# A decoder step's window-cache copies, moved from the channel mixer to the gate stage and issued in natural shape

### What does this kernel compute?

```python
z = einsum('ntd,de->nte', rmsnorm(x), w_in)            # all branches and the gates read z
gates = sigmoid(z[..., OFF_G:].reshape(N, T, 4, 2048))
merged = sum(gates[:, :, b] * (o_b @ p_b) for b in (a, b, c, d))
x = x + rmsnorm(merged @ w_o)
y = gelu(gate) * val            # gate, val = conv(rmsnorm(x) @ w_up), w_up is 2048 x 11264
x = x + rmsnorm(y @ w_down)     # w_down is 5632 x 2048
# the sampled sequences' window caches, W rows of 2 KB each (k and v, 2 heads, 128 floats):
new_buf = concatenate([buf, stack([k, v], 2)], 1)[:, W + T - new_len:]
```

### Which lines change?

The copies leave the channel mixer: `window_copies` and the argument `n` go, and the loop over rounds 2 to 8 and that over 9 and 10 become one. Instead each of the 16 pairs (i, b) of the gate stage issues one DMA right after its sigmoid. Two sequences belong to a pass i: b = 0 copies group 1 of both in one DMA (2032 KB), b = 1 and b = 2 copy group 2 of one sequence each (2048 KB), b = 3 copies group 0 of both (496 KB). Source and destination go to the DMA in their natural shape, without the cut into 16 rows. SyncE's last wait counts 16 DMAs in place of 24.

```diff
-        sp.wait_ge(copied, 3 * NB * 16)
+        sp.wait_ge(copied, 16 * 16)
...
                 e.activation(sig[:, :, :], ps[:, 0:4, 0:TOK], ACT.Sigmoid).then_inc(sig_ready, 1)
+
+                g, n0, nb = ((1, 0, 2), (2, 0, 1), (2, 1, 1), (0, 0, 2))[b]
+                first = NT if g < 2 else 0
+                e.dma_start(o[9 + g][0, bass.ds(i * 2 + n0, nb), 0:WIN_LEN[g] - first],
+                            d[f"cache_win{g}"][0, bass.ds(i * 2 + n0, nb), first:WIN_LEN[g]]).then_inc(copied, 16)
                 hi(unit_no(U_MIX, 20, i, 5 * b + 6))
...
-        def window_copies(n):
-
-            for g in range(3):
-                first = NT if g < 2 else 0
-                dst, src = (a.rearrange("a l v h e -> a (l v h e)").rearrange("a (q f) -> q a f", q=16) for a in
-                            (o[9 + g][0, bass.ds(n, 1), 0:WIN_LEN[g] - first],
-                             d[f"cache_win{g}"][0, bass.ds(n, 1), first:WIN_LEN[g]]))
-                e.dma_start(dst, src).then_inc(copied, 16)
-
-        def ffn_round(i, n=None):
+        def ffn_round(i):
...
-            if n is not None:
-                window_copies(n)
...
-        ffn_round(1, 0)
-        with e.Fori(2, 9) as i:
-            ffn_round(i, i - 1)
-        with e.Fori(9, 11) as i:
+        ffn_round(1)
+        with e.Fori(2, 11) as i:
             ffn_round(i)
```

### What did one profiled run look like?

How to read it: one execution, slowest core, us unless ns; L and a number is a source line. 1 busy time by engine, 2 the same in 40 slices (tenths; PEclk the granted TensorE clock), 3 DMA queues, 4 the chain that set the end, 5 groups by cost and what they waited for, 6 DMA issues and landing times.

```text
span 2224.9 us, 36874 instructions
## 1 busy us (share of the span) xinstructions
PE 2098.1 (94%) x14921; PEld 1924.9 (87%) x14921; DVE 1114.1 (50%) x1108; ACT 773.2 (35%) x643; POOL 81.9 (4%) x172
## 2 busy tenths in 40 slices
PE   7999986799988999999999969999999999999995
PEld 5999984444448999999999959999999999999995
DVE  4333335445554434444443365566556655665664
ACT  4333332323333333333333323433333333333332
POOL 0000003000000000000000010100000000000001
PEclk9999996899999999999999989999999999999998
DMA  6555521477763544455446523666556646654432
GB/s 228 168 168 170 184 72 42 146 201 200 198 200 126 168 162 164 150 171 171 156 159 205 164 82 126 222 231 231 192 191 230 228 163 222 230 170 160 162 113 57
DMA packets 189733, 377.01 MB, mean 169 GB/s; under 512 B 9226, under 2 KB 34082, under 8 KB 188491
## 3 DMA queue, kind: packets, MB, share of 16 engines
q1 hardware_dynamic: 184300, 340.50, 47.8%
q10 hardware_dynamic: 5351, 35.31, 4.6%
HBM read 365.43 MB, written 37.66 MB: 181 GB/s over the span
## 4 chain that ended last, share of the span: by engine, by line
PE 90%; DVE 5%; ACT 2%; issue 1%; SPq 0%; ACTq 0%; DMA 0%; DVEq 0%
PE ps L1500 25%; PE ps L1502 25%; PE ps L1501 25%; PE ps L1482 4%; PE ps L1703 3%; PE ps L1488 1%; DVE m_T L1033 1%; PE ps L1806 1%; PE ps L1807 1%; PE ps L1818 1%; PE ps L1815 1%; PE ps L1821 0%; PE ps L1759 0%; PE ps L1651 0%; DVE w_lo L1016 0%
## 5 line engine op out<-in xcount | busy, mean ns | idle before, releaser
L1016 DVE TENSOR_TENSOR w_lo<-w_raw,w_hi 128x2048 fp32r<-128x2048 f32 (+1 forms) x272 | 614.7, 2261 | 785.1 <-ACT w_hi L704 785.1
L1500 PE MATMUL ps<-xn_hi,w_hi 128*128 128x288 f32 x3104 | 916.7, 295 | 27.9 <-DVE xn_lo L1039 13.8
L1502 PE MATMUL ps<-xn_hi,w_lo 128*128 128x288 f32 x3104 | 917.9, 296 | 0.0
L1501 PE MATMUL ps<-xn_lo,w_hi 128*128 128x288 f32 x3104 | 916.1, 295 | 0.0
L704 ACT ACTIVATE w_hi<-w_raw 128x2048 fp32r<-128x2048 f32 (+1 forms) x272 | 514.3, 1891 | 1041.6 <-PE ps L1502 1038.4
L1500 PEld LDWEIGHTS ps<-xn_hi,w_hi 128*128 128x128 f32 x3104 | 584.5, 188 | 32.3 <-DVE xn_lo L1039 15.4
L1502 PEld LDWEIGHTS ps<-xn_hi,w_lo 128*128 128x128 f32 x3104 | 584.4, 188 | 0.0
L1501 PEld LDWEIGHTS ps<-xn_lo,w_hi 128*128 128x128 f32 x3104 | 584.3, 188 | 0.0
L1500 PE MATMUL ps<-act_hi,w_hi 128*128 128x288 f32 x704 | 207.8, 295 | 2.8 <-DVE act_lo L1401 2.8
L1502 PE MATMUL ps<-act_hi,w_lo 128*128 128x288 f32 x704 | 208.5, 296 | 0.0
L1501 PE MATMUL ps<-act_lo,w_hi 128*128 128x288 f32 x704 | 208.0, 295 | 0.0
(11 more groups left out here) (274 smaller groups left out, 1684.7 us busy)
## 6 DMA issues: line engine op xcount, KB each, us to landing
w_raw<-in_w_in SPq DMA_DIRECT2D x104, 1024.0 KB, 5.0
w_raw<-in_w_up SPq DMA_DIRECT2D x88, 1024.0 KB, 5.1
w_raw<-in_w_down SPq DMA_DIRECT2D x44, 1024.0 KB, 5.1
kv<-in_cache_k SPq DMA_DIRECT2D x64, 256.0 KB, 2.9
kv<-in_cache_v SPq DMA_DIRECT2D x64, 256.0 KB, 2.9
w_raw<-in_w_o SPq DMA_DIRECT2D x16, 1024.0 KB, 5.1
kv<-in_cache_win SPq DMA_DIRECT2D x16, 512.0 KB, 6.5
out<-in_cache_win ACTq DMA_DIRECT2D x8, 1016.0 KB, 7.5
```

Source lines behind the costliest of these rows:

```text
L1016: e.tensor_tensor(w_lo[s][:, 0:k, 0:n], w_raw[slot][:, 0:k, 0:n], w_hi[s][:, 0:k, 0:n].bitcast(F32), ALU.subtract).then_inc(lo_ready, 1)
L1500: e.matmul(dst, w_hi[s][:, r, cols], x_hi[:, k0 + r, :], start=first and r == 0, stop=False)
L1501: e.matmul(dst, w_hi[s][:, r, cols], x_lo[:, k0 + r, :], start=False, stop=False)
L1502: mm = e.matmul(dst, w_lo[s][:, r, cols], x_hi[:, k0 + r, :], start=False, stop=last and r == k - 1)
```

### How fast was the old version?

| what | value |
|---|---|
| median of 3 runs | 2228.84 us (2226.7 to 2231.1) |
| the profiled execution | 2226.7 us, its span 2224.9 us |
| TensorE matmuls busy | 2098.1 us, 94% of the span |
| mean granted TensorE clock | 0.970 of full speed |
| DMA | 377.01 MB, mean 169 GB/s |
| SyncE's queue q1 / ScalarE's queue q10, share of 16 engines | 47.8% / 4.6% |
| one round of the channel mixer | 76.32 us |

### What did the forecast say?

TensorE's matmuls, busy 94% of the span, bound the kernel, losing time only when short of split weights. Four stalls, 4 x (22.2 + 1.9) = 96.4 us, on the 2228.8 us median gave 2325 us, range 2300 to 2365.

### Did it help?

The kernel now needs 3.9% more time.

The changed kernel takes 2317.31 us (median of 4 runs, 2314.57 to 2317.43), the kernel before 2229.97 us (2226.7 to 2234.4). The ratio is 1.0393, with a 95% interval of 1.0377 to 1.0408: 87.3 us slower, 3.9%. The forecast was 2325 us, in a range of 2300 to 2365.

What follows compares the result with a forecast made beforehand.

Steps and rivals of the forecast that it cites:

- Nothing to gain in the channel mixer: Channel mixer: two rounds last 76.32 us with or without copies, so removing them gives nothing; a gain had chance 0.02.
- Two engines for two sequences: Gate stage, b = 0 and 3: copies with outermost dimension 2 use 2 engines; for b = 0 each moves 1016 KB.
- 2.42 us a piece: b = 0 copy: each 63.5 KB piece takes an engine 2.42 us, with 16 pieces on each of two engines.
- rival of slow pieces: Two-engine copy: a pair of engines might pay 3.72 us a piece, making the time 2408 us; chance 0.04.
- One weight packet per piece: Copying engines: one weight packet, then a whole copy piece; a load needs 32 turns and lands after the entire copy.
- rival of longer turns: Copying engines: several weight packets pass per 64 KB piece, giving 2229 to about 2287 us; chance 0.05.
- The delay of p_b: Gate stage, weight load of unit 53 behind the b = 0 copy: lands 16 x 2.42 = 38.7 us late.
- The cover: Gate stage: unit 53's load could land 16.5 us later than now, at 731.4, and still be early enough for TensorE.
- the stall: TensorE in the gate stage: waits 38.7 - 16.5 = 22.2 us for unit 53, once in each of four passes.
- The clock: TensorE after each stall: restarts at half its clock and loses 1.9 us; 0 and twice that were the ends.
- b = 1, 2 and 3 at nothing: Gate stage, other copies: delays of at most 5.4 us (b = 1, 2) and 9.7 to 10.8 (b = 3), costing 0.
- the issues on ScalarE: ScalarE, after each sigmoid: an issue takes 0.53 us of its queue, taken as hidden at 0; 11 us at most.

Runs made afterwards that it cites:

- gate_sixteen: Changed kernel with the two-sequence copies (b = 0 and b = 3) laid out with a 16-fold outermost dimension; 2230.66 us, ratio 0.9999.
- gate_four: Changed kernel with the b = 0 copy issued as two DMAs, one per sequence, each handed over in 4 rows; 2231.29 us, ratio 1.0004.

### Why was the prediction right, and where it was not?

- **Nothing to gain in the channel mixer.** Right: rounds of 76.31 and 76.33 us after, and the kernel without any copy is no faster.
- **Two engines for two sequences.** Right: 336 packets fewer, 240 of them closers, and gate_sixteen removes the loss. The Trainium skill ("DMA: Bandwidth & Descriptors", section "Why a DMA increments its semaphore by 16 and not by 1") gives the rule: the number of engines is the largest up to 16 that divides the outermost dimension larger than 1 of both sides, and a contiguous run can be split first. The traces agree: 2 and 8 runs with gaps closed on 2 and 8 engines, 4 runs gave the delay of 4 engines (21.4 us), and gate_four's contiguous runs closed on 16.
- **2.42 us a piece.** Right: 2.41 measured. The rival of slow pieces falls.
- **One weight packet per piece.** Right: 18 beside 18. The rival of longer turns falls. The same page's section "Queues, rings and completion order" has turns of typically 9 to 17 descriptors; here a turn was one row of 2 KB, and the measurement decides.
- **The delay of p_b** was the term that was mis-sized: 38.7 us forecast, 35.3 measured (40.4 - 5.1). I counted the copy's start from the sigmoid. ScalarE's queue had issued it 2.9 us earlier, while the sigmoid still waited for its table and engine, and its first two pieces start at 708.2 us, 3.5 us ahead of the load's first packets at 711.7. So one of the 16 pieces on each engine was through and the second under way when the load arrived.
- **The cover** of 16.5 us was right within 0.2: 35.3 - 19.0 = 16.3. With the shorter delay the stall is 19.0 us, not 22.2.
- **The clock** was 0.7 us a pass too cheap: 2.6 for 1.9. In two passes the half clock held for 3.8 us of matmuls, near the 3.6 seen at 678 us; in the other two it held for some 6. Nothing here shows why they differ.
- **b = 1, 2 and 3 at nothing, and the issues on ScalarE.** Right in the time: p_c, p_d and p_a land 7.1, 3.1 and 5.7 us late without a wait. Two of the delays themselves were off: behind b = 1 at most 5.4 us was forecast and 7.1 measured, behind b = 3 it was 9.7 to 10.8 and 5.7.

The two size errors partly cancel, which is luck: (19.0 + 2.6) x 4 = 86.4 for (22.2 + 1.9) x 4 = 96.4.

No version here beats the kernel before. The copies are free there, and the floor without copies is the same.

### What carries over to other kernels?

Read the outermost dimension of every large DMA access pattern: runs with gaps spread over as many engines as that dimension divides into, and a small count puts the whole transfer on a few engines. A contiguous run was cut over all 16 even when handed over in 4 rows. Where another queue streams small packets through these engines, its delay is the number of large pieces ahead on the busiest engine times the time of one, but no more of them than the load has packets there (32 here, against 16 pieces of 63.5 KB or 127 of 8 KB). What counts is how that compares with the data held ahead. If the outermost dimension can't be made 16, cut the pieces to the size of the stream's packets, and issue nothing else on that queue until most of them are through.

### What did the runs show of the hardware that was not expected?

- An engine's instruction queue can be held by the issue of a DMA: with some 295 pieces of 2 KB still ahead on each of two engines, an issue took 21.07 us instead of 0.54, and the compute instruction behind it waited. It was let go with some 100 left on each, and an issue with some 55 left wasn't held. What it waits for isn't shown.
- A DMA issue doesn't wait for the activation ahead of it: it went out 2.9 us before that activation started.
- Copies issued just before the turn of a loop lengthened the turn for TensorE from 1.3 to 4.4 us on average, and cost 17 us in three turns with the half clock that follows. The instruction packet after whose start TensorE resumes within 3.0 us came that much later.
